# A hybrid attention and expert-retrieval block: another order of the first projections, of the chunk sums and of the long VectorE steps

### What is the reference?

```python
h = rmsnorm(x, mix_norm_g)
q, k, v, gb, gc, hc = jnp.split(h @ w_in, 6, axis=-1)
# attention, for each block of 128 tokens
z = jnp.einsum('bhqd,bhkd->bhqk', qb, kb) * scale
log_1m = jnp.where(mask, jax.nn.log_sigmoid(-z), 0.0)
suffix = lax.cumsum(log_1m, axis=3, reverse=True) - log_1m
a = jnp.where(mask, jnp.exp(jax.nn.log_sigmoid(z) + suffix), 0.0)
o_attn = jnp.einsum('bhqk,bhkd->bhqd', a, vb)
o_conv = gb * (causal_conv3(gc * hc, conv_w) + conv_b)
x = x + concat(rmsnorm(o_attn), rmsnorm(o_conv)) @ w_out
xn = rmsnorm(x, ffn_norm_g)
# experts, for each chunk of 128 tokens
s1, s2 = (xn @ wq) against keys[0], keys[1]         # 8 heads x 128 scores each
v1, i1 = top_k(s1, 16);  v2, i2 = top_k(s2, 16)
best, pos = top_k(v1[..., :, None] + v2[..., None, :], 16)
w = softmax(best) * gelu(einsum('td,thkd->thk', xn, u_tab[idx]))
x = x + einsum('thk,thkd->td', w, v_tab[idx])
y = rmsnorm(x, final_norm_g)
```

### What does the change do?

Four things. Batch 0's projections take the order of the other batches (k, q, v, hc, gc, gb for each j) and its attention follows all of them; with that the convolution of batch 0 has its temporaries where the other batches have theirs (`rs`, `lb`, `ab`) and the PSUM banks of the common pool. `final_sum` of a chunk, by which VectorE adds the PSUM sums to the accumulator, stands at the chunk's own end for every chunk, and no longer behind the first part of the next chunk's first group. And where the next front step has more than 2.0 of VectorE's listed cost, it is not placed behind part 1 of a group (between the second dots and the weights) but at the next place. Replacements of `N_PROJ` by `len(proj_tiles())` and of `proj_tiles(bi)` by `proj_tiles()` are left out here.

```diff
-def proj_tiles(bi):
-
-    if bi == 0:
-        return ([(kind, j) for j in range(JW) for kind in ("k", "q", "v")]
-                + [(kind, j) for j in range(JW) for kind in ("hc", "gc", "gb")])
+def proj_tiles():
     return [(kind, j) for j in range(JW) for kind in ("k", "q", "v", "hc", "gc", "gb")]
...
-    first_att = k + 3 * JW + 3
...
     done = k
-    if bi == 0:
-        k = first_att
     for c in chunks:
         for m in att_blocks(c):
             at(k, "pe", "att_z", m)
...
+LONG_STEP = 2.0
...
+    def dve_time(step):
+        return sum(COST.get(name, 0.0) for eng, name, *_ in step if eng == "dve")
+
...
                     out.append(("group", c, g, part))
-                    if c > 0 and g == 0 and part == 0:
-                        out.append(("front", "dve", "final_sum", c - 1))
...
                     while nxt[busy] < len(steps[busy]) and spent[busy] < goal:
+                        if part == 1 and dve_time(steps[busy][nxt[busy]]) > LONG_STEP:
+                            break
                         spent[busy] += weight(busy, steps[busy][nxt[busy]])
                         out += phases(steps[busy][nxt[busy]])
                         nxt[busy] += 1
...
-        if c + 1 == CHUNKS or not any(a <= c + 1 < b for a, b in span.values()):
-            out.append(("front", "dve", "final_sum", c))
+        out.append(("front", "dve", "final_sum", c))
...
-            if u[0] == "proj" and u[1] == 0 and u[2] >= 3 * JW:
-                pool_of = "conv"
-            choice = {"all": range(BANKS), "att": range(2, BANKS), "mix": range(2), "conv": (4, 5, 0, 1)}[pool_of]
+            choice = {"all": range(BANKS), "att": range(2, BANKS), "mix": range(2)}[pool_of]
...
-        def conv_home(bi):
-
-            if bi == 0:
-                room = ring[:, RING - 1, :]
-                return room[:, 0:2 + P], room[:, D // 2:D // 2 + P], room[:, D:D + P]
-            return rs[:, 0:TMAX + 2], lb[:, 0, :], ab[:, 0, :]
-
+        hcs = lb[:, 0, :]
+        cu = rs[:, 0:TMAX + 2]
+        ct = ab[:, 0, :]
```

More of the change, by code:

```diff
@@ L74, in groups_ahead @@
     return sum(groups_of(k) for k in range(c))
-def proj_tiles(bi):
-    if bi == 0:
-        return ([(kind, j) for j in range(JW) for kind in ("k", "q", "v")]
-                + [(kind, j) for j in range(JW) for kind in ("hc", "gc", "gb")])
+def proj_tiles():
     return [(kind, j) for j in range(JW) for kind in ("k", "q", "v", "hc", "gc", "gb")]
-N_PROJ = len(proj_tiles(0))
 def att_blocks(c):
@@ L143, in front_steps @@
                         at(k + LATE_FIRST + n * LATE_APART + 2 * gap, eng, *phase)
-    first_att = k + 3 * JW + 3
-    for i, (kind, j) in enumerate(proj_tiles(bi)):
+    for i, (kind, j) in enumerate(proj_tiles()):
         at(k, "pe", "proj", bi, i)
@@ L387, in bank_frees @@
     if name == "gate_h":
-        return [("proj", args[0], proj_tiles(args[0]).index(("gc", args[1])))]
+        return [("proj", args[0], proj_tiles().index(("gc", args[1])))]
     if name == "conv_taps":
-        return [("proj", args[0], proj_tiles(args[0]).index(("gb", args[1])))]
+        return [("proj", args[0], proj_tiles().index(("gb", args[1])))]
     if name == "att_exp":
@@ L412, in build @@
     use_no, bank_no, before, freed_by, free_count = {}, {}, {}, {}, {"act": 0, "dve": 0}
-    turns, holder = {"all": 0, "att": 0, "mix": 0, "conv": 0}, {}
+    turns, holder = {"all": 0, "att": 0, "mix": 0}, {}
     for eng, name, *args in phases:
@@ L427, in build @@
             freed_by[u] = (eng, free_count[eng])
-    per_batch = N_PROJ + KD + LISTS
+    per_batch = len(proj_tiles()) + KD + LISTS
     n_tiles = per_batch * len(BATCHES)
@@ L442, in build @@
     wt_proj = lambda bi, i: bi * per_batch + i
-    wt_out = lambda bi, k: bi * per_batch + N_PROJ + k
-    wt_query = lambda bi, t: bi * per_batch + N_PROJ + KD + t
+    wt_out = lambda bi, k: bi * per_batch + len(proj_tiles()) + k
+    wt_query = lambda bi, t: bi * per_batch + len(proj_tiles()) + KD + t
     att_list = [m for b in BATCHES for c in b for m in att_blocks(c)]
@@ L675, in last_use @@
                 bi, i = divmod(n, per_batch)
-                if i < N_PROJ:
+                if i < len(proj_tiles()):
                     return ("proj", bi, i)
-                if i < N_PROJ + KD:
+                if i < len(proj_tiles()) + KD:
                     return ("out", BATCHES[bi][-1], 1, 1)
-                return ("query", bi, i - N_PROJ - KD)
+                return ("query", bi, i - len(proj_tiles()) - KD)
             def load_w():
@@ L688, in load_w @@
                 i = n % per_batch
-                if i < N_PROJ:
-                    kind, j = proj_tiles(n // per_batch)[i]
+                if i < len(proj_tiles()):
+                    kind, j = proj_tiles()[i]
                     src = w_in[{"q": 0, "k": 1, "v": 2, "gb": 3, "gc": 4, "hc": 5}[kind] * JW + j]
-                elif i < N_PROJ + KD:
-                    k = i - N_PROJ
+                elif i < len(proj_tiles()) + KD:
+                    k = i - len(proj_tiles())
                     src = w_out[0, k * P:(k + 1) * P, :]
                 else:
-                    t = i - N_PROJ - KD
+                    t = i - len(proj_tiles()) - KD
                     src = wq[t]
@@ L883, in front @@
                     bi, t = args
-                    kind, j = proj_tiles(bi)[t]
+                    kind, j = proj_tiles()[t]
                     chunks = BATCHES[bi]
@@ L899, in front @@
                             act.wait_ge(s_u, bi * JW + j)
-                        ins = nc.scalar.activation(conv_home(bi)[1][:, 0:T], src, ACT.Copy)
+                        ins = nc.scalar.activation(hcs[:, 0:T], src, ACT.Copy)
                     ins.then_inc(s_act_free, 1)
@@ L904, in front @@
                     T = len(BATCHES[bi]) * P
-                    cu, _, ct = conv_home(bi)
                     act.wait_ge(s_u, bi * JW + j + 1)
@@ L933, in front @@
                     act.wait_ge(s_o, att_no[(c, 1, 0)] + 1)
-                    act.wait_ge(s_dve_free, freed_by[("proj", batch_of(c), N_PROJ - 1)][1])
+                    act.wait_ge(s_dve_free, freed_by[("proj", batch_of(c), len(proj_tiles()) - 1)][1])
                     if c > BATCHES[batch_of(c)][0]:
@@ L1079, in front @@
                     if half == 0 and kb == c:
-                        freed(("proj", batch_of(c), proj_tiles(batch_of(c)).index(("v", JW - 1))))
+                        freed(("proj", batch_of(c), proj_tiles().index(("v", JW - 1))))
                     b = take(("att", m))
@@ L1237, in front @@
                     T = len(BATCHES[bi]) * P
-                    u = ("proj", bi, proj_tiles(bi).index(("gc", j)))
-                    hc = ("proj", bi, proj_tiles(bi).index(("hc", j)))
-                    cu, hcs = conv_home(bi)[0:2]
+                    u = ("proj", bi, proj_tiles().index(("gc", j)))
+                    hc = ("proj", bi, proj_tiles().index(("hc", j)))
                     dve.wait_ge(s_full, use_no[u] + 1)
@@ L1245, in front @@
                         before = (bi, j - 1) if j else (bi - 1, JW - 1)
-                        gb = ("proj", before[0], proj_tiles(before[0]).index(("gb", before[1])))
+                        gb = ("proj", before[0], proj_tiles().index(("gb", before[1])))
                         dve.wait_ge(s_dve_free, freed_by[gb][1])
@@ L1273, in front @@
                     T = len(BATCHES[bi]) * P
-                    u = ("proj", bi, proj_tiles(bi).index(("gb", j)))
-                    cu, _, ct = conv_home(bi)
+                    u = ("proj", bi, proj_tiles().index(("gb", j)))
                     n = bi * JW + j
```

### Where does the old version spend its time?

One profiled execution on the slowest core, in us unless ns is written; L12 is line 12 of the kernel. 1 busy time (PEld: TensorE's weight loads), 2 busy tenths in 40 slices (PEclk: granted clock), 3 DMA queues, 4 the chain that ended last, 5 costly groups with the idle time before them and its releaser, 6 DMA issues.

```text
span 3122.7 us, 28254 instructions
## 1 busy us (share of the span) xinstructions
PE 2352.1 (75%) x7390; PEld 1248.2 (40%) x7390; DVE 2516.0 (81%) x5568; ACT 970.8 (31%) x2206; POOL 1331.8 (43%) x1152
## 2 busy tenths in 40 slices
PE   8688886798888896777788788677677665565555
PEld 7566463455554452325544334244233211111111
DVE  1688889789988799987678788789977788888887
ACT  2134321312655212233128657212122211112111
POOL 0132323333343233443333343433444577766774
PEclk9899998899989998898989899899798967777777
DMA  7899898999897998999999899999999999999998
GB/s 250 340 364 381 323 419 335 355 405 395 337 349 311 387 387 334 385 393 405 419 420 393 343 376 412 420 420 393 371 418 413 421 422 422 422 421 422 422 422 341
DMA packets 181430, 1199.65 MB, mean 384 GB/s; under 512 B 20272, under 2 KB 20272, under 8 KB 49840
## 3 DMA queue, kind: packets, MB, share of 16 engines
q0 software_dynamic: 147456, 1073.81, 85.1%
q1 hardware_dynamic: 33840, 124.29, 10.3%
HBM read 1189.63 MB, written 8.39 MB: 384 GB/s over the span
## 4 chain that ended last, share of the span: by engine, by line
DMA 28%; DVE 28%; PE 24%; ACT 11%; issue 6%; POOL 2%; POOLq 0%; DVEq 0%; ACTq 0%; SPq 0%
DMA ring<-in_uv,idx 16%; DVE ring L1210 12%; DMA ring<-in_uv,cur_idx 11%; PE vacc L1031 9%; DVE acc L1230 6%; PE bank L1073 5%; PE bank L1141 4%; ACT L838 3%; PE o_ps L1035 1%; ACT diag L863 1%; POOL ring L821 1%; ACT g_ge L859 1%; DMA x_scratch<-xb 1%; DVE lt L1365 1%; DVE g_w L1219 1%
## 5 line engine op out<-in xcount | busy, mean ns | idle before, releaser
L1031 PE MATMUL vacc<-ring,diag 128*128 128x512 f32 x1866 | 1168.7, 753 | 714.6 <-ACT diag L863 713.9
L821 POOL DMA_INDIRECT ring<-in_uv,idx x800 | 924.0, 1155 | 1607.8 <-PE vacc L1031 907.7
L1210 DVE CUSTOM_DVE_ANT_0 ring<-ring,xn 128x1024 f32<-128x1024 f32 x1024 | 1229.8, 1221 | 219.1 <-DMA ring<-in_uv,idx 175.6
L1031 PEld LDWEIGHTS vacc<-ring,diag 128*128 128x128 f32 x1866 | 392.4, 228 | 1354.2 <-ACT diag L863 1013.8
L1230 DVE SCALAR_TENSOR_TENSOR acc<-ring,g_w,acc 128x512 f32<-128x512 f32 (+1 forms) x854 | 690.3, 808 | 40.7 <-DVE g_w L1219 0.5
L859 ACT ACTIVATE g_ge<-dots 128x2 f32<-128x2 f32 (+1 forms) x448 | 91.2, 204 | 1649.0 <-DVE dots L1210 1643.2
L863 ACT ACTIVATE diag<-ident,g_w 128x128 f32<-128x128 f32 x933 | 320.8, 393 | 191.1 <-DVE g_w L1219 190.1
L821 POOL DMA_INDIRECT ring<-in_uv,cur_idx x224 | 284.9, 1272 | 145.3 <-POOL cur_idx L810 80.1
L1073 PE MATMUL bank<-hT,wpool 128*128 128x256 f32 (+2 forms) x1280 | 292.2, 386 | 1.6 <-DVE hT L1268 1.6
L1073 PEld LDWEIGHTS bank<-hT,wpool 128*128 128x128 f32 x1280 | 224.3, 195 | 80.1 <-issue 23.7
L838 ACT ACT_TABLE_LOAD x187 | 239.9, 1283 | 4.1 <-PEq L1526 0.8
(11 more groups left out here) (153 smaller groups left out, 1665.9 us busy)
## 6 DMA issues: line engine op xcount, KB each, us to landing
wpool<-in_w_in SPq DMA_DIRECT2D x96, 512.0 KB
wpool<-in_peer_wq SPq DMA_DIRECT2D x64, 512.0 KB
wpool<-in_w_out SPq DMA_DIRECT2D x32, 512.0 KB
ring<-in_uv,idx POOLq DMA_INDIRECT x800
xb<-in_x SPq DMA_DIRECT2D x13, 512.0 KB
x_scratch<-xb SPq DMA_DIRECT2D x8, 512.0 KB
acc<-x_scratch SPq DMA_DIRECT2D x8, 512.0 KB
out<-acc SPq DMA_DIRECT2D x8, 512.0 KB
```

Source lines behind the costliest of these rows:

```text
L821: nc.gpsimd.indirect_dma_start(ring[:, s, :], None, uv, bass.IndirectOffsetOnAxis(ap=row, axis=0))\
L1031: ins = nc.tensor.matmul(vacc[:, :], diag[:, q * group_of(c) + s, :], ring[:, q * group_of(c) + s, D:D + PE_COLS], start=first and s == 0, ...
L1210: ins = nc.vector.tensor_tensor_reduce(out=ring[:, s, 0:D], in0=ring[:, s, 0:D], in1=xn[:, c % 2, :], scale=1.0, scalar=0.0, op0=ALU.mult, ...
```

### How long did it take before?

| | |
|---|---|
| median of 3 runs | 3129.21 us (3124.42 to 3132.21) |
| profiled execution, its own time | 3124.42 us |
| its span in the profile | 3122.7 us |
| VectorE (DVE) busy | 2516.0 us, 81% |
| TensorE (PE) busy | 2352.1 us, 75% |
| GpSimd (POOL) busy | 1331.8 us, 43% |
| ScalarE (ACT) busy | 970.8 us, 31% |
| DMA | 1199.65 MB, mean 384 GB/s |
| share of the chain that ended last | DMA 28%, DVE 28%, PE 24%, ACT 11% |

### What was predicted before the run?

It took VectorE and the DMA engines both as near their limit in most of chunks 0 and 1, so only idle counts. Terms +1 +4 +6 -9 = +2 us gave likeliest 3131 us, range 3108 to 3153 us.

### Faster or slower?

The kernel now needs 0.8% more time.

The changed kernel takes 3151.28 us, median of 4 runs (3149.39 to 3155.99), against 3129.94 us of the kernel before in the same series (3124.42 to 3132.21): 1.008 times, 95% interval 1.0065 to 1.0093, so 21 us slower. In a second series it took 3151.89 us against 3129.21 us, 1.0066 times (1.0041 to 1.0091).

The account below looks back on a forecast made before the run.

Parts of the forecast that it names:

- The attention of batch 0 by itself: Prologue: batch 0's two attention blocks stand alone for an estimated 10 us; squares start near 67 us against 66.1, about +1 us.
- The start of the scores near 57 us: Prologue: at 1.79 us a tile, twelve more projections in a row after the twelfth end near 57 us; then attention starts.
- The earlier chunk sum: Chunk boundaries: VectorE waits before the next chunk's first dots, which lose their cover; +7 us on VectorE, perhaps +4 at the end.
- The uncovered GELU waits: Between last dots and weights: some 35 newly uncovered groups wait for ScalarE, +15 us on VectorE, put at +6 at the end.
- The 9 us that earlier weights were to return: Same groups: weights about 3.5 us earlier, ring slots released sooner, part of the DMA idle returns; -9 us at the end.
- The strongest way to the other side: Chunks 0 to 5: VectorE sets the pace, all 7 + 15 us stay, nothing returns, 3151 us; slower given 0.35.

### Why was the prediction wrong?

It forecast 3131 us and no change that counts; the kernel took 3151.28 us, 21 us more than before. **The main cause is that each of the three parts adds idle time to VectorE (one of them by way of a later start of the expert loop), and that the time it was to give back does not come: in chunks 0 to 2 the expert rows came in more slowly than before (357, 354 and 366 GB/s instead of 367, 359 and 376), not faster.** From chunk 3 on, at a DMA share of 0.97 to 1.01, nothing changed. No one part carries the loss. Alone they took 1.0017 times (the rule on long steps), 1.001 times (batch 0's order) and 1.002 times (the chunk sums) the kernel before, 15 us together, and only the last is clear of noise by itself; the whole took 1.008 and, in a second series, 1.0066 times; whether the 6 us that are in no single part come of the parts together or are noise stays open. The spans of the stretches, one profiled execution for each kernel, show where each part acts (us; cuts where a chunk's tokens are normed):

| kernel | to chunk 0 | chunk 0 | chunk 1 | chunk 2 | from chunk 3 |
|---|---|---|---|---|---|
| before | 119.7 | 455.6 | 427.7 | 393.3 | 1726.4 |
| long steps alone | 117.9 | 463.9 | 425.8 | 399.6 | 1727.2 |
| batch 0's order alone | 122.3 | 459.1 | 428.0 | 395.5 | 1723.0 |
| chunk sums alone | 122.2 | 457.8 | 437.6 | 394.1 | 1728.9 |
| all | 126.0 | 468.1 | 435.3 | 402.9 | 1723.9 |
| all, second series | 124.9 | 458.1 | 436.7 | 403.3 | 1726.4 |

Means of the three kernels with a part less those of the three without it: batch 0's order +4.5 us ahead of chunk 0, the chunk sums +9.4 us in chunk 1, the long steps +7.6 us in chunk 2 and, with a scatter as large, +5.9 us in chunk 0. Ahead of chunk 0 the three without the new order lie between 117.9 and 122.2 us, the three with it between 122.3 and 126.0. From chunk 3 on there is no difference beyond scatter.

- **The attention of batch 0 by itself, put at 10 us and +1 us net: mis-sized.** It took 13.0 to 13.3 us from the first scores to the squares in every kernel that has it, and 13.0 us with TensorE kept at full clock by added products, which may hold up to 1.8 us of that themselves. One reason is that the two blocks' steps pass TensorE in one order: in the changed kernel the first block's weights were ready at 65.9 us, but its output product started at 67.9, behind the second block's suffix sums. The start of the scores near 57 us was right (55.4 to 57.4). Beside that, TensorE's clock falls: in the changed kernel the granted clock was 0.71 from 56 to 66 us and 0.66 from 73 to 78 us, after waits of 3.0 and 1.2 us on VectorE and ScalarE, where before it was 1.00 from 56 to 66 us and from 69 to 83 us; the first eight products of the output projection took 5.38 us instead of 3.68. That is not what makes the loss: with the clock at 1.00 all the way to chunk 0 in both kernels, the changed one still came 6.2 us later. The Trainium skill ("TensorE: Matmul & The Clock Gate", What's actually happening) says that "the default state is throttled, and activity releases the throttle"; the trace agrees, with a granted clock of 0.71 over attention alone and 1.00 over attention with projections between its steps.
- **The earlier chunk sum, put at 2.4 us of VectorE at the first boundary and +4 us in all: mechanism right, size wrong.** VectorE's wait at that boundary went from 5.44 to 7.69 us with the sums moved alone, as told. But the prediction let about half of it vanish behind the gathers. The delay grew instead: TensorE waited 8.25 us instead of 5.96 for the first group's weights, the second group's eight products took 6.70 us instead of 3.70 at a granted clock of 0.54 instead of 1.00, and the first projection stood 5.8 us further behind the sum. The same wait and the same slow products stand in both executions of the whole change; with TensorE kept busy on both sides the delay is gone (30.9 us from the chunk's start to the first projection, 31.1 before). Chunk 1 ended 9.9 us longer; the other half arose some 270 to 310 us into it, and its cause stays open. The kernel took 7.5 us more by the medians.
- **The uncovered GELU waits, put at +15 us on VectorE: right; that 6 us of them reach the end is not settled.** The wait of the weights went from 163.2 to 179.9 us, in 36 more groups (35 were named). In chunk 2 the rule alone added 7.5 us of this wait and 6.3 us of time, the whole change 9.4 and 9.6 us. From chunk 3 on 4.7 us of it cost nothing.
- **The 9 us that earlier weights were to return: this step turned the forecast.** With the rule on long steps it was to make the kernel 3 us faster on balance; that part alone took 3.2 us more by the medians, and 3 us less lies outside its interval (0.9997 to 1.0038). In chunk 2 VectorE's wait for gathers went from 8.1 to 7.6 us, and the chunk's rate fell from 376 to 370 GB/s. Over chunks 0 to 2 that wait did shrink, from 59.0 to 50.1 us, and to 57.3 and 52.7 us in two executions of the whole change; but other waits took its place, and the chunks took 12.7, 29.6 and 21.4 us longer. The DMA share of 0.91 to 0.95 was read as a limit whose remainder could be filled. In chunk 2 it was not the limit; in chunks 0 and 1 VectorE waited longer for gathers (30.9 and 19.9 us before the change) than for the GELU (9.3 and 11.3), so there the DMA engines are not out of the way. That the idle remainder comes from slots freed late is an inference, and no run tested it.
- **The strongest way to the other side, named with 3151 us, came nearest to what happened, and that its number fits so well is in part luck.** VectorE's added waits for the GELU counted in full in chunk 2, and not from chunk 3 to chunk 5, where the DMA share is 0.97 to 1.00 and the spans did not move. What is missing there was made up by the new order of batch 0 (4.5 us ahead of chunk 0 instead of 1) and the chunk sums (9.4 us in chunk 1 instead of 7 over all chunks).

A lower clock of TensorE as the common cause was tested. With products of no effect in three quarters of TensorE's idle stretches ahead of the groups' sums, the granted clock rose to 0.95 and 0.96 in chunks 0 to 2 of both kernels; the changed one then took 3134.16 us and the one before 3113.65 us. Both gain, and 20.5 us stay between them, so the mean clock does not explain the difference. By place it is less simple. In that pair the differences were 6.2 us ahead of chunk 0, 0.7, 7.1 and 2.9 us in chunks 0 to 2, by one execution each. The loss ahead of chunk 0 stands at a clock of 1.00 in both. The one at the boundary into chunk 1 vanishes. The 7.1 us in chunk 1 arise later, from 250 to 310 us into the chunk, where a long step was moved behind the group's sums: TensorE waits for it, and the granted clock was 0.70 there instead of 1.00 for 12 us, so the clock is not excluded at this place.

The loss in chunk 0 is in good part where the lower clock happened to fall. With the rule on long steps alone it was 8.3 us, of which 5.0 arose around one stretch in which no step had moved, at a granted clock of 0.69 over 20 us instead of 0.98 over 16 us. Of two executions of the whole change, one has the slow stretch and took 468.1 us for chunk 0, the other has not and took 458.1, where the kernels without the rule took 455.6 to 459.1. How much the rule adds to the chance of such a stretch stays open.

### What carries over to other kernels?

Ask first which engine's idle equals the growth in time, stretch by stretch, and whether its added waits were paid there: here VectorE's busy time per chunk was the same to about 1 us; in chunk 2 it waited 9.4 us more for the GELU and the chunk took 9.6 us more, while from chunk 3 on, at a DMA share of 0.97 to 1.01, 4.7 us more of the same wait were free. A step that stands between a request and its answer is cover; moving it out costs the wait for the answer (16.7 us over the kernel), and the earlier answer is worth something only where someone waits for it. A DMA share of 0.91 to 0.95 is no proof that the DMA engines set the pace. And compare stretches in more than one execution of a kernel: chunk 0 of the changed kernel took 468.1 us in one and 458.1 in another.

### What did the runs show of the hardware that was not expected?

Keeping TensorE busy with products of no effect made the unchanged kernel faster: 3113.65 us against 3129.21 us, 0.9948 times (0.9924 to 0.9972), with the granted clock in chunks 0 to 2 at 0.95 and 0.96 instead of 0.89 to 0.93. Which products meet the lower clock also changes from one execution of a kernel to the next: the same 26 matrix instructions of the changed kernel, in the same order, took 3.41, 2.06 and 5.25 us in one trace (the sums of squares, two products of the attention, the first eight of the output projection) and 1.88, 1.10 and 3.70 us in another. The Trainium skill ("TensorE: Matmul & The Clock Gate", What's actually happening) calls the number of slow products at the start of a kernel run-variable; these two traces show the same in the middle of one. A longer wait and a lower clock behind it also went together: where TensorE waited 8.25 us instead of 5.96 for a group's weights, the products of the next group, after a wait as long as before (2.98 or 2.99 us), ran at a granted clock of 0.53 or 0.54 instead of 1.00, in each of three traces.
